# Two fused transformer blocks on one core: order of the first loads, norm steps spread beside other work, and a chunk inverse from commuting factors

**Trace summary.** The page is one execution under the profiler, slowest core; times in us unless marked ns, Lnnn a source line. Parts: engine busy times, 40 slices in busy tenths (PEclk is TensorE's granted clock), DMA queues, the critical chain, the costliest instruction groups (busy, mean ns, idle before and its releaser), DMA issues.

```text
span 3668.3 us, 47977 instructions
## 1 busy us (share of the span) xinstructions
PE 3158.4 (86%) x19536; PEld 2439.6 (67%) x19536; DVE 1767.3 (48%) x2367; ACT 947.7 (26%) x1665; POOL 1973.4 (54%) x1076
## 2 busy tenths in 40 slices
PE   5996496599998768988899997998899998799997
PEld 4674364476776556766677775677677776687885
DVE  6623833344443552566556554285556555422233
ACT  3111022332332232122233323313233332300012
POOL 4720222255455464755566655574666665568773
PEclk9887697799999888999999998999999999899998
DMA  4334133222222234322222223432222221322321
GB/s 139 105 98 75 33 100 116 69 68 77 75 69 66 89 118 135 122 78 75 67 76 67 82 100 124 139 108 64 80 77 75 75 87 64 121 92 92 98 93 63
DMA packets 154412, 325.76 MB, mean 89 GB/s; under 512 B 34417, under 2 KB 71473, under 8 KB 154193
## 3 DMA queue, kind: packets, MB, share of 16 engines
q1 hardware_dynamic: 58752, 213.94, 18.3%
q10 hardware_dynamic: 95440, 108.76, 9.6%
HBM read 279.78 MB, written 42.86 MB: 88 GB/s over the span
## 4 chain that ended last, share of the span: by engine, by line
PE 71%; DVE 18%; ACT 4%; ACTq 2%; DMA 2%; issue 2%; DVEq 0%
PE ps L1712 29%; PE ps L1741 12%; PE ps L1753 11%; PE ps L1943 2%; PE ps L1572 2%; DVE acc_dense L2130 2%; PE ps L1452 1%; DVE ffh_lo L2804 1%; DVE act_lo L2130 1%; PE ps L1482 1%; DVE local L2130 1%; PE ps L1492 1%; ACTq L898 1%; DVE added L2130 1%; DVE rq L2130 1%
## 5 line engine op out<-in xcount | busy, mean ns | idle before, releaser
L530 POOL TENSOR_TENSOR w_hi<-w_raw,ones 128x1024 fp32r<-128x1024 f32 x408 | 806.7, 1977 | 1396.3 <-DMA w_raw<-weights 1381.8
L532 POOL TENSOR_TENSOR w_lo<-w_raw,w_hi 128x1024 fp32r<-128x1024 f32 x408 | 1003.2, 2459 | 32.0
L1712 PE MATMUL ps<-act_hi,w_hi 128*128 128x512 f32 x1696 | 707.8, 417 | 6.5 <-DVE act_lo L2130 6.5
L1712 PE MATMUL ps<-act_lo,w_hi 128*128 128x512 f32 x1696 | 681.8, 402 | 0.0
L1712 PE MATMUL ps<-act_hi,w_lo 128*128 128x512 f32 x1696 | 676.6, 399 | 0.0
L1712 PEld LDWEIGHTS ps<-act_hi,w_hi 128*128 128x128 f32 x1696 | 326.6, 193 | 100.0 <-issue 17.0
L1712 PEld LDWEIGHTS ps<-act_hi,w_lo 128*128 128x128 f32 x1696 | 325.9, 192 | 75.9
L1712 PEld LDWEIGHTS ps<-act_lo,w_hi 128*128 128x128 f32 x1696 | 326.2, 192 | 67.4 <-issue 1.7
L2130 DVE TENSOR_TENSOR acc_dense<-acc_dense,ps 128x512 f32<-128x512 f32 x352 | 242.0, 688 | 243.5 <-PE ps L1741 185.2
L1741 PE MATMUL ps<-w_hi,ffh_hi 128*128 128x512 f32 x704 | 297.8, 423 | 67.1 <-DVE acc_dense L2130 65.9
L634 ACT ACT_TABLE_LOAD x204 | 261.7, 1283 | 301.7 <-PE ps L1712 100.2
(11 more groups left out here) (389 smaller groups left out, 4573.2 us busy)
## 6 DMA issues: line engine op xcount, KB each, us to landing
w_raw<-weights SPq DMA_DIRECT2D x408, 512.0 KB, 3.5
rw<-rw_t ACTq DMA_DIRECT2D x24, 256.0 KB, 2.3
rw<-lora_t ACTq DMA_DIRECT2D x24, 256.0 KB, 2.0
row<-x ACTq DMA_DIRECT2D x8, 512.0 KB, 3.5
row_dense<-x ACTq DMA_DIRECT2D x8, 512.0 KB, 3.6
res<-row_dense ACTq DMA_DIRECT2D x8, 512.0 KB, 2.6
row_mix<-res ACTq DMA_DIRECT2D x8, 512.0 KB, 7.2
res<-row_mix ACTq DMA_DIRECT2D x8, 512.0 KB, 3.4
```

The lines of the kernel that those rows point to most:

```text
L530: pool.tensor_tensor(w_hi[:, s], raw, ones[:, 0:1].to_broadcast([P, 1024]), MUL).then_inc(w_hi_made, 1)
L532: pool.tensor_tensor(w_lo[:, s], raw, w_hi[:, s].bitcast(F32), SUB).then_inc(w_ready, 1)
L1712: mm = pe.matmul(out, ws[w][:, s, P * k:P * k + P], acts[a][:, k, x], start=(k, w, a) == (0, 0, 0), stop=(k, w, a) == (KT - 1, 1, 0))
```

**Old kernel.**

| | before |
|---|---|
| time, median of 3 (us) | 3672.29 |
| profiled execution, its own time / span (us) | 3670.09 / 3668.3 |
| TensorE (PE) busy | 3158.4 us, 86% |
| VectorE (DVE) busy | 1767.3 us, 48% |
| ScalarE (ACT) busy | 947.7 us, 26% |
| GpSimd (POOL) busy | 1973.4 us, 54% |
| mean granted TensorE clock | 0.92 |
| share of the chain that ended last | PE 71%, DVE 18%, ACT 4% |

**Reference program.**

```python
def first_block(x, meta, pre_mix_g, w_in, ...):
    h_res = jnp.concatenate([meta_b, x], axis=1)
    h = rms_norm(h_res, pre_mix_g[l])
    proj = jnp.einsum('bld,dc->blc', h, w_in[l])
    ...  # q1, q2, k1, k2, v, u; o: attention; y: S5, gelu, glu, rms_norm
    mix = jnp.einsum('blc,cd->bld', jnp.concatenate([o, y], axis=-1), w_out[l])
    h_res = h_res + rms_norm(mix, post_mix_g[l])
    h = rms_norm(h_res, pre_ffn_g[l])
    f = jax.nn.silu(jnp.einsum('bld,df->blf', h, w_gate[l])) * jnp.einsum('bld,df->blf', h, w_up[l])
    f = jnp.einsum('blf,fd->bld', f, w_down[l])
    h_res = h_res + rms_norm(f, post_ffn_g[l])
    return h_res[:, N_META:]

def rwkv7_mix(h, mu, w0, w2, a0, a2, g2, k_k, k_a, r_k, ln_w, ln_b):
    ...
    def step(state, inp):
        r_t, w_t, k_t, v_t, kk_t, b_t = inp
        sa = jnp.einsum('bhvk,bhk->bhv', state, -kk_t)
        state = (state * w_t[:, :, None, :] + sa[..., None] * b_t[:, :, None, :]
                 + v_t[..., None] * k_t[:, :, None, :])
        return state, jnp.einsum('bhvk,bhk->bhv', state, r_t)
    _, y = lax.scan(step, jnp.zeros((B, H, N, N)), (tm(r), tm(decay), tm(k), tm(v), tm(kk), tm(kk * a)))
```

**Modification.** There are three parts. First, the rows of x and the first gain are asked for by ScalarE's DMA queue ahead of the constants, and the first norm is put ahead of the small lambda computation. Second, the norm behind the output product of the first block no longer has several of its steps behind one mix step: in phase 1 its six steps follow six attention steps one by one, in phase 2 six RWKV projections one by one (RWKV's scratch tiles move by 16384 bytes, clear of the accumulator that this norm reads). Third, the 16x16 inverses: before, the sum I + X + ... is grown step by step from squares (X2, X4, X8, each multiplied in); now U = (I + X)(I + X2) and V = (I + X4)(I + X8) are made side by side and multiplied. The product count per unit stays 64, but most now write all four quarters of TensorE's array in turn instead of the two on the diagonal, the copies of intermediate squares go through ScalarE in one operation for both halves, and a unit has 14 mix steps instead of 13. Context lines are cut.

```diff
...
-    rw_t = place("rw_t", [P, 2, BANK], F32, AT_MIX)
-    lora_t = place("lora_t", [P, 2, BANK], F32, AT_MIX + 4096)
-    wa = place("wa", [P, BANK], F32, AT_MIX + 8192)
-    sgd = place("sgd", [P, BANK], F32, AT_MIX + 10240)
-    lora_w = place("lora_w", [P, 4 * P], F32, AT_MIX + 12288)
-    lora_g = place("lora_g", [P, 4 * P], F32, AT_MIX + 14336)
+    rw_t = place("rw_t", [P, 2, BANK], F32, AT_MIX + 16384)
+    lora_t = place("lora_t", [P, 2, BANK], F32, AT_MIX + 20480)
+    wa = place("wa", [P, BANK], F32, AT_MIX + 24576)
+    sgd = place("sgd", [P, BANK], F32, AT_MIX + 26624)
+    lora_w = place("lora_w", [P, 4 * P], F32, AT_MIX + 28672)
+    lora_g = place("lora_g", [P, 4 * P], F32, AT_MIX + 30720)
...
-    xp = place("xp", [P, 4, CH], F32, AT_MIX + 14336)
-    xt = [place("xt_a", [P, 4, CH], F32, AT_MIX + 15360), place("xt_b", [P, 4, CH], F32, AT_MIX + 16384)]
+    zi_next = place("zi_next", [P, 2, 2, 2, CH], F32, AT_MIX + 6144)
+    uv = place("uv", [P, 4, 2, CH], F32, AT_MIX + 14336)
+    xt = place("xt", [P, 4, CH], F32, AT_MIX + 16384)
...
-        "mm": ("toks", "pairs", "sq0", "kv", "sq1", "sq2", "sq3", "z0", "m0", "z1", "m1", "wu", "parts", "step0", "step1"),
-        "dve": ("nt", "nx", "adds", "xt1", "xt2", "inv2", "inv3", "m0", "m1", "fold", "st1", "st0"),
-        "act": ("toks", "xp1", "kv", "xp2", "xt3", "it0", "it1", "wu", "y"),
+        "mm": ("toks", "pairs", "sq0", "kv", "sq1", "sq2", "sq3", "sq4", "z0", "m0", "z1", "m1", "wu", "parts", "step0", "step1"),
+        "dve": ("nt", "nx", "adds", "sums", "inv3", "m0", "m1", "fold", "st1", "st0"),
+        "act": ("toks", "x1", "kv", "x2", "uv", "it0", "it1", "wu", "y"),
...
     def token_starts(us):
...
-    NORM_STEPS, RET_STEPS, RW_STEPS = HALF + 2, 4 * HALF + 1, 13 * NT + 4
+    NORM_STEPS, RET_STEPS, RW_STEPS = HALF + 2, 4 * HALF + 1, 14 * NT + 4
...
     def fills_heads(ahead, through, rest):
-        return [ahead, 0, 0, 0] + [ahead] + spread(through - 2 * ahead, ATT_STEPS - 1) + [8, 4, 4, rest - through - 16]
+        return [ahead, 0, 0, 0] + [ahead] + spread(8 * HALF - 2 * ahead, 6) + [1] * NORM_STEPS + spread(through - 8 * HALF - NORM_STEPS, ATT_STEPS - 7 - NORM_STEPS) + [8, 4, 4, rest - through - 16]
...
-             2: fills([10, 8, 6, 6, 4, 4], [0] * RW_TILES, len(first_starts)),
+             2: fills([8, 8, 6, 6, 4, 0], [1] * NORM_STEPS + [0] * (RW_TILES - NORM_STEPS), len(first_starts)),
...
-                for _ in range(7):
+                for _ in range(8):
...
         def first_norm():
...
-            act.dma_start(gain_first[:, :], t["pre_mix_g"].partition_broadcast(P)).then_inc(gain_landed, 16)
-            for n in range(3):
-                load_row(0, n)
...
         def lambda_value():
-            take(arg_ready, 2)
+            take(arg_ready)
...
         def project():
...
+            act.wait_ge(const_landed, 16 * 6)
...
         def rwkv(h):
...
-            by_side, two_sides = zi[:, :].rearrange("p s a j n -> p s (a j n)"), ps[:, 5:8:2, 0:256]
+            by_side, by_side_next = [a[:, :].rearrange("p s a j n -> p s (a j n)") for a in (zi, zi_next)]
+            two_sides = ps[:, 5:8:2, 0:256]
...
-                rw_kept(v, "sq0", xp[:, :, :], units(bank(2, 0, 256)), "xp1")
+                rw_kept(v, "sq0", by_side, ps[:, 6:8, 0:256], "x1")
...
-                rw_kept(v, "sq1", xp[:, :, :], units(bank(2, 0, 256)), "xp2")
-                yield
-                rw_kept(v, "sq2", xt[1][:, :, :], units(bank(3, 0, 256)), "xt3")
+                rw_kept(v, "sq1", by_side_next, ps[:, 6:8, 0:256], "x2")
+                yield
+                yield
+                act.wait_ge(rw_mm, nth("mm", "sq3", v))
+                give(fn(uv[:, 0:3].rearrange("p k j n -> p (k j n)"), bank(2, 0, 3 * P), ACT.Copy), act_step)
+                mark(fn(uv[:, 3].rearrange("p j n -> p (j n)"), bank(3, 0, P), ACT.Copy), rw_act, nth("act", "uv", v))
...
+        for n in range(3):
+            load_row(0, n)
+        act.dma_start(gain_first[:, :], t["pre_mix_g"].partition_broadcast(P)).then_inc(gain_landed, 16)
...
+        act.preload_act_table_set("natural_log_exp_and_others")
+        take(arg_ready)
+        first_norm()
...
-        act.preload_act_table_set("natural_log_exp_and_others")
-        first_norm()
...
+        def side_products(lhs, rhs, at, before, after):
...
+            for j in range(2):
+                for side in range(2):
+                    for c in range(2):
+                        rows = head(c ^ side * before)
+                        mm = pe.matmul(ps[head(c ^ side * after), 6 + side, at + CH * j:at + CH * j + CH], lhs(rows, side, j), rhs(rows, side, j), start=True, stop=True)
+            return mm
...
+        def of_units(a):
+            return lambda rows, side, j: a[rows, 2 * side + j]
...
+        def of_side(a, n):
+            return lambda rows, side, j: a[rows, side, n, j]
...
         def rw_level0(v):
...
-            x = nx[:, :, 0]
-            chunk_products(3, x, xt[0])
-            mark(chunk_products(2, xt[0], x), rw_mm, nth("mm", "sq0", v))
+            x = lambda rows, side, j: nx[rows, 2 * side + j, 0]
+            side_products(x, of_units(xt), 0, 0, 1)
+            mark(side_products(of_units(xt), x, P, 0, 1), rw_mm, nth("mm", "sq0", v))
...
         def rw_level1(v):
-            pe.wait_ge(rw_dve, nth("dve", "xt1", v))
-            pe.wait_ge(rw_act, nth("act", "xp1", v))
-            chunk_products(3, xp, xt[1])
-            chunk_products(2, xt[1], xp)
-            mark(chunk_products(1, xt[1], inv), rw_mm, nth("mm", "sq1", v))
+            pe.wait_ge(rw_act, nth("act", "x1", v))
+            side_products(of_side(zi, 1), of_side(zi, 0), 0, 1, 0)
+            mark(side_products(of_side(zi, 0), of_side(zi, 1), P, 1, 0), rw_mm, nth("mm", "sq1", v))
...
         def rw_turn(v):
...
         def rw_level2(v):
-            pe.wait_ge(rw_dve, nth("dve", "xt2", v))
-            pe.wait_ge(rw_act, nth("act", "xp2", v))
-            chunk_products(3, xp, xt[0])
-            mark(chunk_products(1, xt[0], inv), rw_mm, nth("mm", "sq2", v))
+            pe.wait_ge(rw_act, nth("act", "x2", v))
+            mark(side_products(of_side(zi_next, 0), of_side(zi_next, 1), 0, 0, 1), rw_mm, nth("mm", "sq2", v))
...
         def rw_level3(v):
-            pe.wait_ge(rw_dve, nth("dve", "inv2", v))
-            pe.wait_ge(rw_act, nth("act", "xt3", v))
-            mark(chunk_products(2, xt[1], inv), rw_mm, nth("mm", "sq3", v))
+            pe.wait_ge(rw_dve, nth("dve", "sums", v))
+            side_products(of_side(zi_next, 1), of_units(xt), 0, 0, 1)
+            for side in range(2):
+                for j in range(2):
+                    for c in range(2):
+                        at = P * (1 + side) + CH * j
+                        mm = pe.matmul(ps[head(c), 6, at:at + CH], zi[head(c), side, 0, j], inv[head(c), 2 * side + j], start=True, stop=True)
+            mark(mm, rw_mm, nth("mm", "sq3", v))
...
+        def rw_level4(v):
+            pe.wait_ge(rw_act, nth("act", "uv", v))
+            mark(side_products(lambda rows, side, j: uv[rows, 3 * side, j], lambda rows, side, j: uv[rows, 1 + side, j], 0, 1, 0), rw_mm, nth("mm", "sq4", v))
...
         def rw_off_product(v, n):
...
+                yield
+                rw_level4(v)
...
-            tt_mark(xt[0][:, :, :], n_t[:, :, :], four_units(kmask[:, 5:6]), MUL, rw_dve, nth("dve", "nt", v))
+            tt_mark(xt[:, :, :], n_t[:, :, :], four_units(kmask[:, 5:6]), MUL, rw_dve, nth("dve", "nt", v))
...
-            tt(inv[:, :, :], nx[:, :, 0], id2[:, :].unsqueeze(1).to_broadcast([P, 4, CH]), ADD)
...
+        def identities(*shape):
+            one = id2[:, :]
+            for _ in shape:
+                one = one.unsqueeze(1)
+            return one.to_broadcast([P, *shape, CH])
...
         def rw_level0(v):
...
-            mark(dve.tensor_copy(xt[1][:, :, :], units(bank(3, 0, 256))), rw_dve, nth("dve", "xt1", v))
+            tt(xt[:, :, :], xt[:, :, :], identities(4), ADD)
...
         def rw_level1(v):
...
-            tt(inv[:, :, :], inv[:, :, :], units(bank(1, 0, 256)), ADD)
-            mark(dve.tensor_copy(xt[0][:, :, :], units(bank(3, 0, 256))), rw_dve, nth("dve", "xt2", v))
...
-        def rw_add_to_inverse(v, stage, b, mark_as):
-            dve.wait_ge(rw_mm, nth("mm", stage, v))
-            tt_mark(inv[:, :, :], inv[:, :, :], units(bank(b, 0, 256)), ADD, rw_dve, nth("dve", mark_as, v))
+            tt(zi[:, :, 0], zi[:, :, 0], identities(2, 2), ADD)
...
+        def rw_level2(v):
+            dve.wait_ge(rw_mm, nth("mm", "sq2", v))
+            units_of_sides = inv[:, :, :].rearrange("p (s j) n -> p s j n", s=2)
+            tt(units_of_sides, ps[:, 6:8, 0:P].rearrange("p s (j n) -> p s j n", j=2), identities(2, 2), ADD)
+            tt_mark(zi_next[:, :, 1], zi_next[:, :, 1], identities(2, 2), ADD, rw_dve, nth("dve", "sums", v))
...
+        def rw_level4(v):
+            dve.wait_ge(rw_mm, nth("mm", "sq4", v))
```

(10 more changed lines are left out.)

**Outcome.** The edit cost 1.3% of the run time.

| | before | after |
|---|---|---|
| time, median (us) | 3675.7 (3667.94 to 3681.34) | 3723.26 (3719.96 to 3726.33) |
| ratio to before, 95% interval | | 1.0133 [1.0104, 1.0161] |
| span of the profiled execution (us) | 3668.3 | 3720.4 |

The change makes the kernel 48 us slower. The first fence is the top of the page of the changed kernel, the second its longest waits of TensorE over the whole span (line waited for: us in total, times, longest).

A forecast was written before the change was run, and what follows sets the result against it. TensorE, busy for 86% of the span, was taken to bound the kernel. The terms 6 + 16 + 13 + 3 + 8 = 46 us were cut to 41 for new waits, giving 3631 us, range 3602 to 3660.

The forecast's parts named there:

- main step: Norms of phases 1 and 2: about 17 us of wait remains in each, so 16 us and 13 us come back.
- the comparison with phase 3: Phase 3's norm, one step per RWKV projection, costs 16.4 us; hence about 17 us remaining in phases 1 and 2.
- The 3 us that it added for a higher clock: Added to the norms of phases 1 and 2: shorter idle keeps the granted clock up, 3 us.
- The inverse: In the RWKV stretches: at most 61 us of TensorE idle to win, 8 us expected back in all.
- The start: At the kernel's start: rows asked for first land some 12 us earlier, 6 us expected back.
- The way to the other side: Norm steps hold up evacuations TensorE needs; sixteen extra steps each expose about 2 us: 3695 us, chance of slower 0.03.

**Why the prediction was wrong.**

**The prediction's main step failed.** It said that a norm step behind each attention step or RWKV projection would hide the norm: TensorE had waited 33 and 30 us for the norm's rows in phases 1 and 2, and it took 17 us as what would remain in each, from the 16 us that an already spread norm costs in phase 3. Measured were 36 us of wait in phase 1 and 66 us in phase 2. With the norm of phase 2 put back the kernel took 3681.1 us, with both put back 3643.2 us, against 3723.3 us for the change: spreading costs 42 us in phase 2 and 38 us in phase 1. That is the main cause of the outcome. Everything else in the change wins 34 us. The three are differences of medians of the same runs, each good to some 10 us, so that 42 + 38 - 34 = 46 us has to meet the measured loss of 48 us; it is no check of its own.

**Why the spread norm of phase 2 costs time.** Every engine executes in order, and the norm step was put behind the projection on each of them. Here is one round, in the timeline of the changed kernel (start, length, engine, line, work, and in brackets the idle time before it and what ended it):

```profile
1435.19 0.69 ACT L635 ACTIVATE rw_t<-ps,rw_vec_s 128x512 f32<-128x512 f32 x1 [10.25 <-PE ps L1719]
...
1436.17 0.75 DVE L2166 SCALAR_TENSOR_TENSOR rw_t<-ps,rw_vec_s,rw_t 128x511 f32<-128x511 f32 x1
...
1437.37 1.28 ACT L635 ACT_TABLE_LOAD   x1 [1.49 <-DVE rw_t L2166]
...
1439.75 1.06 ACT L635 ACTIVATE squares_first<-acc_mix 128x1024 bf16<-128x1024 f32 x1 [0.40 <-ACT lora_t L635]
...
1440.92 1.28 ACT L635 ACT_TABLE_LOAD   x1
1442.21 0.29 ACT L635 ACTIVATE small<-small 128x1 f32<-128x1 f32 x1
1442.53 1.28 ACT L635 ACT_TABLE_LOAD   x1
...
1443.93 1.04 ACT L635 ACTIVATE squares_first<-row_dense 128x1024 bf16<-128x1024 f32 x1
...
1445.08 1.28 ACT L635 ACT_TABLE_LOAD   x1
1446.38 0.29 ACT L635 ACTIVATE small<-small 128x1 f32<-128x1 f32 x1
1446.69 1.28 ACT L635 ACT_TABLE_LOAD   x1
1447.98 0.20 ACT L635 ACTIVATE small<-small 128x1 f32<-128x1 f32 x1
1448.21 0.34 ACTq L945 DMA_DIRECT2D row_dense<-x  x1
...
1451.71 1.28 DVE L2166 SCALAR_TENSOR_TENSOR acc_mix<-acc_mix,small,gain_post_dense 128x1024 f32<-128x1024 f32 x1 [14.79 <-DMA row_dense<-x]
...
1454.28 1.28 DVE L2166 SCALAR_TENSOR_TENSOR xn_dense<-row_dense,small,gain_dense 128x1024 f32<-128x1024 f32 x1
...
1455.62 1.97 PE L1697 MATMUL ps<-ident,xn_dense 128*128 128x128 f32 x8 [19.48 <-DVE xn_dense L2166]
```

ScalarE and VectorE can't start the norm step before the projection is evacuated, and TensorE can't start the next projection before the norm step's transposes. The projection never runs beside the norm; each step is one full round: projection, evacuation, two root means with a table load ahead of each function, the request for rows of x (issued only at the end of ScalarE's part), three passes of VectorE, transposes. TensorE stands idle 19.48 us in this one.

VectorE's order lengthens it too: the rows of x it waits for belong to the next tile. The tile that TensorE waits for has its root at 1448.18, but its pass stands third in VectorE's program, behind those rows, and starts at 1454.28. Two of the four waits are of this kind (19.48 and 19.40 us); the last round, which loads no rows, has a wait of 9.87 us. Another order on VectorE was not tried.

From the end of the output product to the end of the norm TensorE was busy for 43.30 of 113 us, at 0.69 of full clock:

```profile
1392.00:1505.00 113.00, 43.30 (x154) 32.53 (x154) 26.03 (x31) 50.72 (x72) 28.37 (x13) 0.69 0.22 75
```

Before, the norm by itself took 37 us there (from 1359 to 1396 us), and the projections followed with almost no gap:

```profile
1359.00:1396.00 37.00, 7.54 (x33) 6.10 (x32) 23.72 (x20) 19.29 (x42) 5.09 (x2) 0.53 0.28 100
1396.00:1500.00 104.00, 101.82 (x401) 74.48 (x400) 14.94 (x33) 23.09 (x33) 59.84 (x28) 0.99 0.45 150
```

That the order on TensorE is the larger part of the cause was shown by moving its transposes behind the next projection and leaving all else: the wait fell from 66 to 32 us and the time by 25 of the 42 us, to 3698.7 us. What makes up the other 17 us was not shown; the table loads are one candidate, the order on VectorE another.

**Table loads are a part of it.** The norm uses Ln and Exp, the projections Tanh and Sigmoid. At the line that makes nearly all of them, the changed kernel has 222 table loads of 1.28 us and the kernel before 204; with only phase 2's norm put back there are 204 again. With the projections' functions replaced by a copy, so that nothing switched from step to step, 14 us came back (3709.1 us). This and the other order on TensorE were not run together, so the two gains may overlap. The section "Table sets: the hidden batching unit" of the Trainium skill, page "ScalarE: Activation LUTs", says that one set holds both Ln and Exp. In the norm by itself, with that set asked for once, the trace agrees: one load for all four row tiles. Once Sigmoid came between, the fence above shows a load before Ln and another before Exp, twice per step; there the trace does not agree. On how loads are placed, the page "ScalarE activation tables: per-element evaluation and per-set limits", section "Table sets in the compiler and the runtime", says that it is done block by block, by the longest run; no run here tests that.

**Why the comparison with phase 3 misled.** Phase 3's norm has one root mean and one pass of VectorE per tile, with no residual and no reload of x. The prediction took the cost of phase 3's norm, 16.4 us of waits, for those of phases 1 and 2. It named their longer chain, yet priced it at nearly nothing: 17 against 16.4 us. And it subtracted the work of a step from the wait as if both ran side by side, without asking in which order each engine holds the two. In a round as shown above, a longer chain is paid in full once per step. The 3 us that it added for a higher clock did not come either: the mean granted clock over the span is 0.912, and it was 0.920 before.

**Phase 1.** The norm steps were put behind attention steps, which have waits of their own. The stretches from the last output product ahead of the norm, and then to phase 1's last gated step, before and after:

```profile
655.00:724.00 69.00, 31.89 (x128) 24.29 (x127) 29.15 (x30) 23.74 (x53) 17.99 (x8) 0.65 0.20 71
724.00:1300.00 576.00, 516.80 (x2232) 389.78 (x2232) 245.74 (x315) 177.19 (x271) 297.90 (x135) 0.96 0.24 77
```

```profile
656.00:742.00 86.00, 40.80 (x162) 29.37 (x162) 34.37 (x39) 25.93 (x61) 17.10 (x8) 0.66 0.16 58
742.00:1335.00 593.00, 524.11 (x2197) 395.12 (x2198) 232.46 (x306) 175.91 (x265) 294.72 (x135) 0.93 0.23 74
```

A norm step gives TensorE 2 us of transposes; the attention step lost the three or four dense products that had filled its own waits. So the stretch is 86 instead of 69 us long, and TensorE is no better used in it (47% busy, before 46%). It gets some four attention steps further, but that is worth nothing later: the rest takes 593 instead of 576 us, with 69 instead of 59 us of idle. TensorE is also busy 7 us longer there with 35 matmuls fewer, at a clock of 0.93 instead of 0.96. That spreading costs 38 us in phase 1 is shown, by the run with phase 2's norm put back against the one with both. The split into these two parts is read from the trace. Why the later part got slower is open: its fill is now four dense products behind every attention step, where it was three or four, and that was not tried by itself. With TensorE's transposes moved behind the next attention step, the wait for the norm's rows fell by 19 us and the time did not move by more than the noise (1.0131 against 1.0133 of before), so in this phase it is not the order on TensorE alone.

**The inverse was mis-sized, on the good side.** The prediction bounded it by TensorE's idle time in the RWKV stretches, 61 us, named the denser products, and expected 8 us in all, 14 with the loads. The kernel with both norms put back is 34 us faster than before. A large part of the gain is in busy time, which an idle bound can't see. These are the largest groups of the inverse's matmuls, before and in that kernel:

```profile
L1943 PE MATMUL ps<-inv,xt_b 64*64 64x64 f32 x512 | 21.0, 221 | 0.0
...
L1959 PE MATMUL ps<-zi 64*64 64x64 f32 x512 | 11.1, 224 | 0.0
```

Over all 2048 records of the inverse's products TensorE is busy 84 us before and 57 us in that kernel, 27 us less. The changed kernel has this gain too. 32 records that write all four quarters of the array in turn take 0.48 us from the first start to the last, where the old squares on the two diagonal quarters took 0.93 us. In time, the gain stands in phase 2's RWKV stretch alone. Here it is before, with both norms put back, and with the old inverse and an empty fourteenth step per unit:

```profile
1692.00:2211.00 519.00, 470.66 (x4953) 364.31 (x4952) 303.45 (x417) 164.77 (x275) 319.97 (x215) 0.95 0.25 79
1683.00:2171.00 488.00, 454.02 (x4951) 347.86 (x4951) 293.57 (x408) 169.44 (x279) 322.55 (x216) 0.97 0.26 83
1703.00:2211.00 508.00, 466.36 (x4950) 361.43 (x4949) 292.36 (x416) 162.43 (x270) 320.96 (x215) 0.97 0.25 79
```

Of the 31 us, 17 are busy time and 14 idle time. The empty step alone shows 11 us here; over the whole kernel it took 0.9989 of before, with an interval that allows 10 us at most, so the wider spread of dense steps is not the main part. In phase 3's stretch TensorE is busy 514 instead of 523 us, but idle 51 instead of 43, and the stretch is as long (565 and 566 us). Why phase 3 gives nothing is not settled. Loads and inverse were not run apart.

**The start was over-sized.** 6 us were expected. The first normalised tile started at 16.69 instead of 21.02 us, held by the constants that now queue behind the rows (15.83 us of wait for the last of them instead of 10.72). The first projection started at 55.56 instead of 57.52 us, 2 us earlier, and so in every trace with the new start. What is left of it at the end can't be read: at 317 us, where TensorE waits for tables coming back from memory, the changed kernel's trace shows nothing of the 2 us, and other traces of the same first part stand between 7 us ahead of before and 4 us behind.

**The way to the other side that the prediction named** came nearest: in-order engines, with norm steps between the projections' evacuations, at 3695 us and a chance of 3%. It had the order right and the wait the other way round, as TensorE stood waiting for the norm's rows and not for evacuations. Its second half, a cost of the sixteen extra steps, did not show: the old inverse with the extra steps took 0.9989 of before. It deserved the first place: the round could have been read off the order of the two generators in the listing.

**What to carry to other kernels.**

When two chains are interleaved on in-order engines, draw one step across all engines before taking a wait as hidden: work A hides chain B only where the engine that would wait for B has A's next piece ahead of B's consumer in its program. A step that brings the bottleneck engine 2 us and another engine 8 us or more, as ScalarE's part of the round above, is no filler. Where it takes the place of real filler behind a chain that has waits of its own, those waits may open again; the trace of phase 1 points to that, no run shows it by itself. And an idle bound says nothing about a change that makes the bottleneck's own instructions cheaper.

**What the runs showed of the hardware.**

- Small float32 matmuls (64x64 by 64 columns; the trace has two records for each product of the program) start 30 ns apart in the mean when they alternate between the two diagonal quarters of TensorE's array, and 15 ns over all four quarters (32 records: 0.93 and 0.48 us from first to last start). They start in groups, one group about every 59 ns in both: two records within 7 ns, or four within 21 ns. The Trainium skill, page "TensorEngine Tiling (Array Packing)", section "Available Configurations", lists 64x64 as four tiles, and the runs agree, as four records start almost together.
- A table load between two activations costs 1.28 us and nothing visible beside it: the load at 1446.69 starts 0.02 us after the activation before it ends, and the next activation starts at 1447.98. From the start of the first of these two activations to the end of the second it is 1.80 us; without a load between, two such activations take 0.53 us together.
- After waits of 10 to 20 us TensorE ran at the lower of its two levels (1.2 instead of 2.4 GHz) for part of the time: the granted clock was 0.69 over phase 2's norm, and 0.98 over 1512 to 1600 us, where TensorE was busy for 85.82 of 88 us.
